# Moving one block's feed-forward part from the head of an encoder kernel to its end

**Profiler page.** The page is one execution under the profiler, slowest core; times in us unless marked ns, Lnnn a source line. Parts: engine busy times, 40 slices in busy tenths (PEclk is TensorE's granted clock), DMA queues, the critical chain, the costliest instruction groups (busy, mean ns, idle before and its releaser), DMA issues.

```text
span 4973.3 us, 74981 instructions; the slowest of 8 cores (4964.0 to 4973.3 us)
## 1 busy us (share of the span) xinstructions
PE 4625.6 (93%) x26296; PEld 2276.0 (46%) x26296; DVE 2256.7 (45%) x3591; ACT 1367.1 (27%) x2113; POOL 586.5 (12%) x942
## 2 busy tenths in 40 slices
PE   2704999999999999999999999999999999999998
PEld 1301545454544445454545444454545454444544
DVE  2401545454545445454545454444545454544443
ACT  1301232232322222232323223223223232232321
POOL 1111010101011010101010111101010101111010
PEclk8857999999999999999999999999999999999999
DMA  8884454545445454545454454545454545545443
GB/s 169 142 103 110 155 184 143 186 153 187 160 168 175 162 171 165 177 153 188 140 195 153 174 169 161 174 166 177 155 186 136 197 145 182 177 154 174 167 169 115
DMA packets 180380, 810.15 MB, mean 163 GB/s; under 512 B 16176, under 2 KB 62896, under 8 KB 116016
## 3 DMA queue, kind: packets, MB, share of 16 engines
q1 hardware_dynamic: 98928, 650.67, 37.9%
q0 software_dynamic: 81088, 154.68, 12.9%
HBM read 795.33 MB, written 73.92 MB: 175 GB/s over the span
## 4 chain that ended last, share of the span: by engine, by line
PE 90%; DMA 6%; another core or an unknown queue 1%; POOL 1%; issue 1%; DVE 0%; ACT 0%; SPq 0%; POOLq 0%; DVEq 0%; ACTq 0%
PE ps L422 83%; DMA s_wfi<-w_fi 3%; PE ps L653 3%; PE ps L687 2%; PE ps L455 2%; DMA s_win<-w_in 1%; DMA sb_xin<-x 1%; DMA sb_xw<-x 1%; ACT sb_xntm L428 0%; DMA s_wbr<-w_ab 0%; POOL s_wfi L306 0%; POOL sb_st L432 0%; POOL s_win L306 0%; DVE sb_xntm L442 0%
## 5 line engine op out<-in xcount | busy, mean ns | idle before, releaser
L422 PE MATMUL ps<-sb_mx,sb_ring 128*128 128x512 bf16 x7040 | 1576.6, 379 | 0.9 <-DVE sb_mx L458 0.9
L422 PE MATMUL ps<-sb_xnT,sb_ring 128*128 128x512 bf16 (+1 forms) x5856 | 1307.6, 378 | 205.4 <-DVE sb_cT L620 201.7
L422 PEld LDWEIGHTS ps<-sb_mx,sb_ring 128*128 128x128 bf16 x7040 | 686.2, 98 | 763.4 <-issue 4.7
L422 PEld LDWEIGHTS ps<-sb_xnT,sb_ring 128*128 128x128 bf16 x5856 | 565.6, 98 | 874.5 <-issue 224.1
L422 PE MATMUL ps<-sb_ring,sb_hT 128*128 128x512 bf16 x3536 | 794.2, 380 | 38.2 <-ACT sb_kT L511 38.2
L422 PEld LDWEIGHTS ps<-sb_ring,sb_hT 128*128 128x128 bf16 x3536 | 342.1, 98 | 421.1 <-issue 42.2
L808 ACT ACTIVATE sb_tmp<-ps 128x512 f32<-128x512 f32 x440 | 262.8, 597 | 929.9 <-PE ps L422 870.1
L810 DVE SCALAR_TENSOR_TENSOR sb_tmp<-sb_tmp,ps 128x512 f32<-128x512 f32 x440 | 302.4, 687 | 470.8 <-ACT sb_tmp L808 421.0
L743 DVE SCALAR_TENSOR_TENSOR sb_tmp<-sb_tmp,ps 128x512 f32<-128x512 f32 x320 | 219.6, 687 | 577.8 <-PE ps L422 568.8
L430 POOL TENSOR_SCALAR sb_st<-sb_st 128x1 f32<-128x1 f32 x244 | 53.7, 220 | 3179.1 <-ACT sb_xntm L428 2460.5
L728 ACT ACTIVATE sb_tmp<-ps,sb_bg 128x512 f32<-128x512 f32 x320 | 219.5, 687 | 636.2 <-PE ps L422 577.1
(11 more groups left out here) (70 smaller groups left out, 3070.8 us busy)
## 6 DMA issues: line engine op xcount, KB each, us to landing
sb_ring<-s_wfi SPq DMA_DIRECT2D x220, 1024.0 KB, 5.4
sb_ring<-s_win SPq DMA_DIRECT2D x200, 1024.0 KB, 6.9
sb_ring<-s_wfd SPq DMA_DIRECT2D x80, 768.0 KB, 4.2
sb_ring<-s_wfd SPq DMA_DIRECT2D x80, 640.0 KB, 3.9
sb_ring<-s_wbr SPq DMA_DIRECT2D x40, 1024.0 KB, 5.5
sb_xw<-x POOLq DMA_DIRECT2D x80, 512.0 KB, 9.2
sb_ring<-s_wout SPq DMA_DIRECT2D x40, 1024.0 KB, 9.2
y<-sb_xw POOLq DMA_DIRECT2D x80, 512.0 KB, 6.5
```

The lines of the kernel that those rows point to most:

```text
L422: S.op("pe", lambda e, l=l, r=r, k=k: e.matmul(out_ap, l, r, start=(start and k == 0), stop=(stop and k == n - 1), skip_group_check=not (s ...
```

**Old kernel.**

- median of 3 runs: 4972.99 us (4971.72 to 4981.46)
- profiled execution: 4974.81 us, span of its slowest core 4973.3 us
- PE busy: 4625.6 us, 93% of the span
- DVE, ACT, POOL busy: 45%, 27%, 12%
- DMA traffic: 810.15 MB, mean 163 GB/s
- slice 1 to 4 of 40, PE busy tenths: 2, 7, 0, 4, and 9 in nearly all that follow
- chain that ended last: PE 90%, DMA 6%

**Computes.**

```python
# D_MODEL 1024, 8 heads x 64, D_CONV 512, D_FF 2816; x: 10 sequences of 8192 tokens (a 128 x 64 grid), f32
def layer(x):
    xn = rms_norm(x, norm_mix_g)
    q, k, v, u, bg, cg, gl = split(xn @ w_in)            # 1024 x 5120
    a = neighbourhood_attention(q, k, v, rpb)            # window of 8 grid rows x 16 columns, softmax(s + bias)
    c = bg * short_conv(cg * u, conv_w)                  # depthwise, width 3
    g_a, g_c = split(sigmoid(gl + b_gate))
    x = x + (g_a * (a @ w_attn_branch) + g_c * (c @ w_conv_branch)) @ w_out     # the mixer
    gate, up = split(rms_norm(x, norm_ffn_g) @ w_ffn_in) # 1024 x 5632
    x = x + (silu(gate) * up) @ w_ffn_down               # 2816 x 1024, the feed-forward part
    return rms_norm(x, norm_final_g)
```

**Change tried.** The feed-forward part of block 1 is taken out of its place and run at the end, beside that of block 20: the rows of block 1 after its mixer are written to DRAM and read back into buffers that are free by then. In the head, two mixers (blocks 1 and 2) follow each other. Casts are issued a few groups ahead of their use, and not all at once; x tiles, gains and constants are loaded on SyncE in the order of need; some sums go from GpSimd to VectorE while casts are being issued; the convolution of block 1 is woven behind its inputs, and the eight bias tables are staged in eight buffers in place of two. The sum of the work is the same, plus the 2 MB written and read back.

```diff
+        def w_ffn():
+            out = []
             for ph in range(2):
                 out += [("wfi", ph * NG0 + gi) for gi in range((NG0, NG1)[ph])]
                 out += [("wfd", ph, n, s) for n in range(2) for s in range(2)]
             return out
-        wseq = [("win", 1), ("win", 2), ("win", 0), ("win", 3), ("win", 5)]
-        for b in range(1, NB + 1):
-            wseq = wseq + w_block(b)
+        wseq = [("win", 1), ("win", 2), ("win", 0), ("win", 3), ("win", 5)] + [("win", 0)] + KVW + w_mixer(1)
+        for b in range(2, NB + 1):
+            wseq = wseq + w_mixer(b) + w_ffn()
+        wseq = wseq + w_ffn()
...
+        def cast_upto(n):
+            while wstate["cast"] < min(n, len(first_use)):
+                cast_group(first_use[wstate["cast"]])
+                wstate["cast"] += 1
+        def casts_at(u):
+            early = (4, 5, 6, 8, 8, 11, 11, 12, 12, 13)
+            return early[u] if u < len(early) else 14 + (u - len(early)) * 3 // 4
+        def wfill(upto):
+            while wstate["load"] < min(upto, len(wseq), wstate["cap"]):
...
+                cast_upto(first_use.index(wseq[li]) + 1)
                 S.op("sp", lambda e, sl=sl, src=src: e.dma_start(out=ring[sl][:, 0:src.shape[1]], in_=src),
                      R=[wgR[wseq[li]]], W=[ringR[sl]], dma=f"ring{sl}")
+        def wnext(expect, keep=0):
+            cast_upto(casts_at(wstate["use"]))
...
+        def side_engine():
+            return "dve" if casting["on"] else "pool"
+        def move_in():
+            S.op("sp", lambda e: e.dma_start(out=xnT[1][:, :, :], in_=hT[:, 0:8, :]), R=xnT0R, W=xnTR[1], dma="mv")
+            guest["on"] = False
+        def spill(i):
+            S.op("sp", lambda e: e.dma_start(out=s_x1[i], in_=xw[:, i, :]), R=[xwR[i]], W=[x1R[i]], dma=f"x1s{i}")
+        def unspill():
+            for i in range(4):
+                ap, res, key = last_rows[i]
+                S.op("pool", lambda e, i=i, ap=ap: e.dma_start(out=ap, in_=s_x1[i]), R=[x1R[i]], W=[res], dma=key)
+        def norm_spilled(i):
+            ap, res, _ = last_rows[i]
+            xn_of["f", 1, i] = norm_tile(ap, res, gffn, gainR["ffn"])
...
-        for gk in first_use[3:]:
-            cast_group(gk)
...
-        weave(kv_units((0, 1, 2)) + q_units(1), [], extras=hx)
-        weave(z_units((0, 1, 2)), attn_chunks(1))
...
-        for b in range(1, NB + 1):
+        cast_upto(4)
+        memsets()
+        early_load(0)
+        cload(gmix[:, :], gmix_d, "c7", gainR["mix"])
+        early_load(1)
+        cload(ident[:, :], ident_d, "c8", identR)
...
+        weave(kv + q_units(1), [], extras=hx)
+        weave(z_units((0, 1, 2)), attn_chunks(1), extras=conv_behind_z(1))
+        weave(q_units(2), trs(3))
+        weave(kv_units((3,)), attn_chunks(2, (0, 1)))
+        weave(z_units((3,)), attn_chunks(2, (2, 3)))
+        weave(bg_units(1) + merge_units(1), [], extras=pre_slow(4, 0))
+        move_in()
+        weave(wout_units(1), [], extras=conv_extras(2) + [(0.3 + 0.23 * i, lambda i=i: spill(i)) for i in range(4)])
         for i in range(4):
+            load_xw(2, i)
+        for b in range(2, NB + 1):
             nt = b + 2
             if b < NB:
+                weave(bg_units(b) + merge_units(b), [], extras=pre_slow(4, 2) if b == 2 else ())
+                weave(q_units(b + 1) + wout_units(b), trs(nt))
+                weave(kv_units((nt,)) + z_units((nt,)), [norm2_tr(b, i) for i in range(4)], lead=0.35 if b == 2 else 0.25)
                 weave(ffn_units(b), attn_chunks(b + 1), extras=conv_extras(b + 1) + pre_extras(nt + 1))
+                casting["on"] = False
             else:
-                weave(wout_units(b), [])
-                while waiting:
-                    tick()
-                weave([], [norm2_tr(b, i) for i in range(4)])
+                unspill()
+                weave(bg_units(b) + merge_units(b), [], extras=[(0.4 + 0.15 * i, lambda i=i: norm_spilled(i)) for i in range(4)])
+                weave(wout_units(b), [norm2_tr(1, i) for i in range(4)], until=0.5)
+                weave(ffn_units(1, (last_mx, last_mxR), last_rows), [norm2_tr(b, i) for i in range(4)], lead=0.08, until=0.3)
                 weave(ffn_units(b), [])
```

More of the change, by code:

```diff
@@ L1 @@
+import math
 import numpy as np
@@ L184, in build_program @@
     s_wfd = nc.dram_tensor("s_wfd", [2, 128, 22, 512], BF16).ap()
+    s_x1 = nc.dram_tensor("s_x1", [4, 128, D], F32).ap()
     es = ExitStack()
@@ L207, in build_program @@
         constR = Res("const")
+        gainR = {"mix": Res("gmix"), "ffn": Res("gffn"), "fin": Res("gfin")}
+        identR = Res("ident")
+        neghR = Res("negh")
         xnT = [sb(f"xnT{i}", [128, 8, 512], BF16) for i in range(2)]
@@ L287, in build_program @@
[L287 to L297, removed]
@@ L298, in build_program, with cload, const_loads @@
-        S.op("dve", lambda e: e.tensor_scalar(out=bg16[:, :], in0=bg16[:, :], scalar1=0.5, scalar2=None, op0=ALU.mult),
-             R=[constR], W=[constR])
+        def cload(dst, src, key, res):
+            S.op("sp", lambda e, d=dst, s=src: e.dma_start(out=d, in_=s), W=[res], dma=key)
+        def const_loads():
+            for n, (dst, src) in enumerate(((rbias, rb_d), (bg16, bg16_d), (cw, cw_d), (cm, cm_d), (cvt, cv_d))):
+                cload(dst[:, :], src, f"c{n}", partR[n])
+            cload(gffn[:, :], gffn_d, "c5", gainR["ffn"])
+            cload(gfin[:, :], gfin_d, "c6", gainR["fin"])
@@ new lines, in build_program, with memsets, const_work @@
+        partR = [Res(f"part{n}") for n in range(5)]
+        def memsets():
+            S.op("dve", lambda e: e.memset(negh[:, :], -0.5), W=[neghR])
+            S.op("dve", lambda e: e.memset(pH[:, :], 0.0), W=[pHR])
+            for i in range(3):
+                S.op("dve", lambda e, i=i: e.memset(vv[i][:, :, :, 64:65], 1.0), W=vR[i])
+            S.op("dve", lambda e: e.memset(qT[:, :, :, :], 0.0), W=[qTR])
+        def const_work():
+            cm3 = cm[:, :].rearrange("p (b t) -> p b t", t=2)
+            for c in range(4):
+                S.op("dve", lambda e, c=c: e.tensor_scalar(out=w0m[:, c, :], in0=cm3[:, :, 0], scalar1=cw[:, c * 3:c * 3 + 1],
+                                                            scalar2=None, op0=ALU.mult), R=partR, W=[constR])
+                S.op("dve", lambda e, c=c: e.tensor_scalar(out=w2m[:, c, :], in0=cm3[:, :, 1], scalar1=cw[:, c * 3 + 2:c * 3 + 3],
+                                                            scalar2=None, op0=ALU.mult), R=partR, W=[constR])
+            S.op("dve", lambda e: e.tensor_scalar(out=bg16[:, :], in0=bg16[:, :], scalar1=0.5, scalar2=None, op0=ALU.mult),
+                 R=partR, W=[constR])
@@ L335, in build_program, with er_stage @@
         er5 = er[:, :, :].rearrange("p o (h r q) -> p o h r q", h=NH, r=2)
-        egR = [Res("eg0"), Res("eg1")]
+        def er_stage(h):
+            if h < 2:
+                return mx[:, 4 * h:4 * h + 4, :], [r for c in range(4 * h, 4 * h + 4) for r in mxR[c]]
+            if h < 5:
+                return zT[h - 2][:, :, :], [zTR[h - 2]]
+            return ((aT[:, :, :], aTR), (cT[:, :, :], cTR), (hT[:, 8:12, :], hTR[8:12]))[h - 5]
         def er_head(h):
-            sl = h % 2
-            eg = mx[:, 4 * sl:4 * sl + 4, :].rearrange("p a b -> p (a b)").bitcast(F32)[:, 0:960].rearrange(
-                "p (d q) -> p d q", d=15)
+            buf, res = er_stage(h)
+            eg = buf.rearrange("p a b -> p (a b)").bitcast(F32)[:, 0:960].rearrange("p (d q) -> p d q", d=15)
             def load():
-                S.op("sp", lambda e: e.dma_start(out=eg, in_=rpbx_d[:, h, :, :]), W=[egR[sl]], dma=f"egh{sl}")
+                S.op("sp", lambda e: e.dma_start(out=eg, in_=rpbx_d[:, h, :, :]), W=res, dma=f"egh{h}")
             def work():
-                S.op("act", lambda e: e.activation(out=eg, in_=eg, func=AF.Exp), R=[egR[sl]], W=[egR[sl]])
+                S.op("act", lambda e: e.activation(out=eg, in_=eg, func=AF.Exp), R=res, W=res)
                 for qr in range(2):
@@ L373, in w_block, with w_mixer @@
             return out
-        wseq = [("win", 1), ("win", 2), ("win", 0), ("win", 3), ("win", 5)]
-        for b in range(1, NB + 1):
-            wseq = wseq + w_block(b)
+        def w_mixer(b):
+            out = [("win", 4), ("wbr", 0), ("win", 6), ("win", 7), ("wbr", 1), ("win", 8), ("win", 9)]
+            if 1 < b < NB:
+                out += [("win", 0)]
+            out += [("wout", 0), ("wout", 1)]
+            if 1 < b < NB:
+                out += KVW
+            return out
+        wseq = [("win", 1), ("win", 2), ("win", 0), ("win", 3), ("win", 5)] + [("win", 0)] + KVW + w_mixer(1)
+        for b in range(2, NB + 1):
+            wseq = wseq + w_mixer(b) + w_ffn()
+        wseq = wseq + w_ffn()
         first_use = list(dict.fromkeys(wseq))
@@ L390, in group_src @@
             return s_wfd[gk[2]][:, k0:k1, :].rearrange("p k w -> p (k w)")
[L392 to L397, removed]
```

(143 more changed lines are left out.)

57 lines of the change are left out of this document (20 added, 37 removed).

**After the run.** The edit saved 2.4% of the run time.

The changed kernel took 4854.52 us (median; 4852.56 to 4868.13), a ratio of 0.976 to the kernel before (95% interval 0.9743 to 0.9776), some 118 us less. Forecast were 4780 us, with 4715 to 4840 as the range: faster, as foretold, but by 118 us where 193 were expected. In some executions of a kernel the cores of one half of the chip run at a lower clock and take longer; all times here are medians of the other executions.

What follows compares the result with a forecast made beforehand. The DMA engines, mostly casting, were taken to bound the head and TensorE the rest: 4973 - 321 + 150 - 9 = 4793 us, lowered to 4780 us for quicker casts, range 4715 to 4840 us.

Steps and rivals of the forecast that it cites:

- there the DMA engines bound: Head, first 443 us: the DMA engines limit at a share of 0.83, mostly the software queue with casts; 321 us lost.
- the change gives TensorE work to do under them: Head: about 390 us of TensorE work fits before the last cast is needed, 310 projections with attention, 80 feed-forward.
- a loss of about 150 us: Head: TensorE time still lost after the change, some 545 us of DMA against 390 us of work, replacing 321.
- 9 us: End of the kernel: the 9 us gap is covered by block 1's feed-forward matmuls.
- The rival of serial waits: Head: some 30 groups each wait 29 us for cast and load, 890 us in all, near 5100 us; slower, chance 0.03.

**Why the prediction was right in its direction and wrong in its size.**

**Main cause of the outcome.** The kernel became faster because TensorE no longer waits in the head until GpSimd has issued every cast: the x loads and the sums are off GpSimd, and only some of the casts stand ahead of each norm there. In the kernel before, VectorE waited 189.6 us for GpSimd, 169.5 of them at one time, and TensorE stood for 201.4 us behind it; in the changed kernel VectorE waits 58.9 us for it from 285 to 515 us. By stretches, TensorE's idle time fell from 201.0 us at that stop to 72.7 in the two mixers that now stand there; the start, whose loads come earlier, gave another 28.9 us (99.5 to 70.6), and the attention took back 23.7 (20.5 to 44.2). With the x loads on SyncE, the norms and sums on VectorE and block 3's tiles normed during block 1's mixer, but the feed-forward part left in its place and the casts issued in one go, the kernel before took 4845.0 us against 4981.9 us, a ratio of 0.9732 (0.9703 to 0.976); the change as a whole has 0.976 (0.9743 to 0.9776). So a GpSimd stream with nothing urgent behind the casts is enough for the whole gain. The changed kernel was not run with its feed-forward part put back.

**Why GpSimd was held at all.** GpSimd's long stops at the casts were the kernel's own waits. A group that is cast in two DMAs names one resource for both, so that the second is not issued until the first has landed: 17 such groups, and 17 waits of 281.1 us together in the kernel before (152.3, 74.5 and 54.3), none at a group cast in one DMA. No run gave the two DMAs a resource each, so whether the norms would have been late without these waits stays open.

**Right: the place and the direction.** The prediction said that the loss lay in the first 443 us and that it would shrink. TensorE's idle time in the head fell from 321 to 187.6 us.

**Wrong: the step "there the DMA engines bound".** It was read off a busy share of 0.83 and off the casts' part of it, and the loss was then taken as DMA time less TensorE's work, 545 less 390 us. The DMA time was forecast well: up to the issue of the last cast, at 552 us, the hardware queue took 212 us for 64.1 MB (forecast 215 for 62), the software queue 258 (forecast 275 for the casts). But a busy DMA engine in a stretch where TensorE stands still says only that both are so, not that one waits for the other. The list of waits named VectorE, 201.4 us, and its own list named GpSimd. With that stop undone, TensorE worked for 291 instead of 122 us of the same 443 while the same casts ran. In the changed kernel only 51.5 of the 187.6 us are waits for weights.

**Wrong: the step "the change gives TensorE work to do under them".** Work was there: the mixer and the feed-forward part of block 1, with the casts of the mixer's weights issued by about 202 us. What kept TensorE from it was the stop behind GpSimd. No run shows a gain of the moved part. With the norms also out of GpSimd's queue the changed kernel took 4813.8 us, a ratio of 0.9668, which is 32 us below the old order with the same work off GpSimd. But there block 1's attention starts at 126.0 us and in the old order at 174.9: the earlier loads and the order of the casts give a lead of 48.9 us, more than the 32, before any moved work comes in.

**Mis-sized: the terms "a loss of about 150 us" in the head and "9 us" gained at the end.** The first measured 187.6 us. Of the way from the sum, 4793 us before it was rounded down to 4780, to 4853.4 us, 37.6 us are more idle time in the head. Another 12.3 us are more busy time of TensorE for the same matmuls. In the first 505 us the projection matmuls of 128x512 took 0.247 us of busy time each (154.8 us for 628), at a granted clock of 0.82 to 0.89 from 50 us on, and behind it 0.225 us at 1.00 (1210.0 us for 5389); more of the work now falls into the head. The last 10 us are the second term: the 7.2 us wait of TensorE for the last block's second norm is gone, because other matmuls run there, but the kernel goes on for 18.4 us behind its last matmul, where it was 12.5, and small gaps ahead of 4800 us add up to 9.5 us, where they were 5.0; outside the head TensorE idles 27.9 us where it was 26.7. Three things make up the loss in the head in place of a DMA bound:

- Up to 125 us TensorE idles 70.6 us, 43.7 of them in two waits for the first weights. Without casts it waits 11.8 us for them.
- In the attention of blocks 1 and 2, from 125 to 285 us, TensorE idles 44.2 us of 160, and the prediction priced that work as if it ran without gaps. With no casts at all TensorE was still busy for only 107.1 of 150 us there, and the DMA engines at 0.11; it waits for the chain of exponential and product. Half of it, 20.5 us for block 1, was in the head before the change too. Block 2's attention was then woven into block 1's feed-forward part, where TensorE was busy for 356.6 of 357 us. Moving that part to the end took this cover away, a cost of some 22 to 24 us that the prediction did not see.
- In the two mixers TensorE idles 72.7 us, of which only 7.5 us (4.4 and 3.1) wait for weights. 50.1 us are waits for VectorE, which waits for norms that GpSimd has behind casts. With the norms' scales made on VectorE both waits were gone and the kernel was 46 us faster. So the change kept a piece of the fault that it otherwise mends.

**What of the casts' rate is true.** The last cast, estimated to end near 545 us, is issued at 552 us and lands after that, so the estimate was somewhat short; with the norms' scales on VectorE it is issued by 502 us. TensorE's last long wait in the head ends at 503 us, before either. Without casts the changed kernel took 4752.7 us, about 110 us less by ratio. 46 of these are the norms in the queue, and some 32 are at the start, where the attention of block 1 then begins at 92.6 us and not at 124.4: there the first casts do bind TensorE. With the norms freed, the DMA engines are at 0.96 from 285 to 505 us, and waits of TensorE for loads, of weights and of an x tile by way of ScalarE, add up to 33.7 us (19.7, 10.5 and 3.5). There the casts limit by their share of the engines, as the next bound and not the first.

**The rival of serial waits.** The way to slower, each group waited for in series with its cast and load, near 5100 us, did not come about: in the mixers only 7.5 us of TensorE's waits are for weights. The two halves in series that it counted are there, but they held GpSimd, and with it the norms, and not the loads. When all casts were issued at once in the changed kernel, it took 4889.6 us, 28 us more by ratio, with a new wait of 95.3 us for one norm behind the casts. Issuing casts a few groups ahead is worth that much.

**What to carry to other kernels.**

When an engine both issues long DMAs and does small steps of a chain that TensorE needs, look at that engine's own waits before the DMA share: whatever stands behind an issue that waits, waits as long. Ask of each such wait whether the data need it or only the way in which the program names its resources. Move the small steps, or the plain loads, to another engine first; that is cheaper than moving work, and it shows what the true bound is. And before a stage is moved, ask what is woven into it: what it covered must find another cover.

**What the runs showed of the hardware.**

The issue of a cast from DRAM to DRAM is short: one of w_fi takes 0.83 us of GpSimd's time, and four in a row went out in 3.59 us at the start of the changed kernel. Its landing is long: 9.7 us for half a group of w_fi in the median, and GpSimd stood 53.42 us for the landing of the one behind four casts of w_fd. GpSimd's waits at the casts of w_fi, 207.0 us in nine waits in the first 515 us of the changed kernel, are waits of the program for such a landing; no run here shows GpSimd held by a cast without one. Up to 552 us the software queue, which carries the casts, took 258 us of the engines' time for 29.9 MB, 8.6 us per MB, and the hardware queue's plain loads 212 us for 64.1 MB, 3.3 us per MB.

The Trainium skill, "DMA: Bandwidth & Descriptors", section "SWDGE vs HWDGE vs iDMA", states that a DMA that casts has to be issued from GpSimd. No run here tries another way; the experiments moved the other work. In the section "Issuing engines are not separate DMA queues" the Trainium skill says that spreading issues over engines saves only the sequencer's time, which it calls usually small. The 0.83 us of an issue beside the 9.7 us of its landing agree with that. The 134 us by ratio that came of taking x loads, norms and sums off GpSimd, with the casts unchanged, are no saving of issue time: that work no longer stood behind GpSimd's waits.
